# Moving the v pass's loads of stored activations from SP's queue to ScalarE's

## What was changed

The function `gate_load`, which loads one step's stored activations, leaves SP's program and is written into ScalarE's. Steps 0 and 1 are loaded there ahead of the gelu of u step 62, steps 2 and 3 after the store of u step 63, and each later one two steps ahead, behind ScalarE's own work of the step. SP keeps the v chunks and the loads of `wg`.

```diff
@@ -491,15 +491,6 @@
             for par in range(2):
                 sp.dma_start(wg[par][:, :, :, :], wd_i[:, :, 4 * par:4 * par + 4, :]).then_inc(s_e[f"wg{par}"], 16)
 
-            def gate_load(s0, i=0):
-
-                par = s0 % 2
-                if s0 < 2:
-                    sp.wait_ge(s_u[f"st{par}"], 16)
-                else:
-                    sp.wait_ge(s_e["wa"], 2 * (s0 - 1) + 8 * i)
-                sp.dma_start(gin[par], gd[s0 + 4 * i]).then_inc(s_e[f"ga{par}"], 16)
-
             def spread_load(s0, i=0):
 
                 par = (s0 // 2) % 2
@@ -507,22 +498,17 @@
                 sp.dma_start(wg[par][:, :, :, :], wd_i[:, :, bass.ds(2 * s0 + 8 * i, 4), :]
                              ).then_inc(s_e[f"wg{par}"], 16)
 
-            gate_load(0)
             load(sp, C_V, A["v_l"][0])
             load(sp, C_V + 1, A["v_l"][1])
-            gate_load(1)
             load(sp, C_V + 2, A["v_l"][2])
             for par in range(2):
                 sp.wait_ge(s_u[f"st{par}"], 16 * (PEER_STEPS // 2))
             with sp.Fori(0, PEER_STEPS // 4 - 1) as i:
                 for q in range(4):
                     load(sp, C_V + 3 + q + 4 * i, A["v_l"][4 * i + q + 3], C_V + 3 + q)
-                    gate_load(2 + q, i)
                     if q % 2 == 1:
                         spread_load(3 + q, i)
-            gate_load(PEER_STEPS - 2)
             load(sp, C_V + PEER_STEPS - 1, A["v_l"][PEER_STEPS - 1])
-            gate_load(PEER_STEPS - 1)
 
             sp.dma_start(poolw[:, :], A["pool_l"]).then_inc(ld_const, 16)
 
@@ -811,6 +797,13 @@
                         unit_gelu(W_END + q, m, i)
                     unit_store(W_END + q, i)
 
+            def gate_load(s0, i=0):
+
+                par = s0 % 2
+                if s0 >= 2:
+                    act.wait_ge(s_e["wa"], 2 * (s0 - 1) + 8 * i)
+                act.dma_start(gin[par], gd[s0 + 4 * i]).then_inc(s_e[f"ga{par}"], 16)
+
             def peer_act(s0, i=0, has_split=True):
 
                 if has_split and s0 >= 2:
@@ -823,18 +816,30 @@
 
             for s in range(PEER_STEPS - 4, PEER_STEPS):
                 split_hi(act, C_PEER + s + 2)
+                if s == PEER_STEPS - 2:
+                    act.wait_ge(s_w["prod"], TD // 4)
+                    for m in range(2):
+                        act.wait_ge(s_u[f"st{m}"], 16)
+                        gate_load(m)
                 for m in range(2):
                     if s == PEER_STEPS - 1:
                         peer_act(m)
                     unit_gelu(s, m)
                 unit_store(s)
+                if s == PEER_STEPS - 1:
+                    for m in range(2):
+                        act.wait_ge(s_u[f"st{m}"], 32)
+                        gate_load(2 + m)
             split_hi(act, C_V + 2)
             split_hi(act, C_V + 3)
             act.wait_ge(s_g["used"], ROUNDS)
             act.activation(row_act[:, :], row_act[:, :], ACT.Gelu).then_inc(s_g["gelu"], 1)
+            for par in range(2):
+                act.wait_ge(s_u[f"st{par}"], 16 * (PEER_STEPS // 2))
             with act.Fori(0, PEER_STEPS // 4 - 1) as i:
                 for q in range(4):
                     peer_act(2 + q, i)
+                    gate_load(4 + q, i)
             for s in range(PEER_STEPS - 2, PEER_STEPS):
                 peer_act(s, has_split=s + 2 < PEER_STEPS)
```

## The program it belongs to

```python
def peer(h, w_query, sub_keys, expert_u, expert_v):
    ...                                     # top 16 experts per head and token: indices ib, gates gb
    def one_block(args):
        xb, ib, gb = args
        u = expert_u[ib]
        a = jax.nn.gelu(jnp.einsum('thkd,td->thk', u, xb).astype(jnp.float32), approximate=False)
        w = (gb * a).astype(expert_v.dtype)
        return jnp.einsum('thk,thkd->td', w, expert_v[ib])
```

## The kernel as it stood

| | us |
|---|---|
| median of 3 runs | 2954.36 |
| the profiled execution, its own time | 2943.87 |
| its span in the trace | 2942.1 |
| TensorE busy | 2740.6 (93%) |
| VectorE busy | 2237.4 (76%) |
| ScalarE busy | 950.0 (32%) |
| GpSimd busy | 385.4 (13%) |
| first and last `wa` product (L1476) starts | 1221.4 and 1753.5 |
| SP's share of the chain that ended last (SPq) | 0% |

### Its profile

One profiled execution on the slowest core, in us unless ns is written; L12 is line 12 of the kernel. 1 busy time (PEld: TensorE's weight loads), 2 busy tenths in 40 slices (PEclk: granted clock), 3 DMA queues, 4 the chain that ended last, 5 costly groups with the idle time before them and its releaser, 6 DMA issues.

```text
span 2942.1 us, 38559 instructions
## 1 busy us (share of the span) xinstructions
PE 2740.6 (93%) x13661; PEld 2338.5 (79%) x13661; DVE 2237.4 (76%) x3584; ACT 950.0 (32%) x1238; POOL 385.4 (13%) x275
## 2 busy tenths in 40 slices
PE   6987789997999999999999997999999987999998
PEld 5653457897999999999999994888877832788886
DVE  6467747999899977678888878778786465577786
ACT  3221433342444433333333322222233254322222
POOL 0000000013122244333333330000000000000000
PEclk9986899999999999999999997999999998999998
DMA  5235002256787799999999970223222200132221
GB/s 220 92 111 179 33 29 74 88 210 208 263 297 294 289 356 364 353 340 355 340 348 349 345 281 36 93 86 107 86 79 100 87 14 1 52 106 93 98 102 51
DMA packets 159036, 515.54 MB, mean 175 GB/s; under 512 B 11744, under 2 KB 77664, under 8 KB 127328
## 3 DMA queue, kind: packets, MB, share of 16 engines
q1 hardware_dynamic: 109840, 326.62, 31.3%
q0 software_dynamic: 36864, 134.23, 12.6%
q10 hardware_dynamic: 12240, 53.48, 4.5%
HBM read 461.86 MB, written 52.43 MB: 175 GB/s over the span
## 4 chain that ended last, share of the span: by engine, by line
PE 73%; DVE 17%; DMA 4%; issue 2%; ACT 2%; POOL 0%; SPq 0%; DVEq 0%; ACTq 0%
PE ps L379 21%; PE ps L383 21%; PE ps L382 21%; PE ps L2086 3%; DVE sb_wL L349 2%; DMA sb_stage<-w_ada_l 1%; DMA sb_rows<-u_rows,sb_row_at 1%; PE ps L264 1%; PE ps L2273 1%; DVE sb_stats L1714 1%; DMA sb_stage<-v_l 1%; DVE sb_rows L1322 1%; PE ps L2016 1%; DVE sb_ada_sum L1181 1%; PE ps L1805 1%
## 5 line engine op out<-in xcount | busy, mean ns | idle before, releaser
L379 PE MATMUL ps<-sb_hL,sb_wH 128*128 128x512 f32 (+1 forms) x2240 | 839.3, 375 | 36.3 <-DVE sb_wL L349 18.8
L383 PE MATMUL ps<-sb_hH,sb_wH 128*128 128x512 f32 (+1 forms) x2240 | 821.8, 367 | 0.0
L382 PE MATMUL ps<-sb_hH,sb_wL 128*128 128x512 f32 (+1 forms) x2240 | 821.2, 367 | 0.0
L349 DVE TENSOR_TENSOR sb_wL<-sb_stage,sb_wH 128x2048 fp32r<-128x2048 f32 (+2 forms) x256 | 536.7, 2099 | 200.6 <-ACT sb_wH L344 199.7
L344 ACT ACTIVATE sb_wH<-sb_stage 128x2048 fp32r<-128x2048 f32 (+2 forms) x256 | 445.5, 1757 | 321.3 <-PE ps L379 168.5
L379 PEld LDWEIGHTS ps<-sb_hL,sb_wH 128*128 128x128 f32 x2240 | 424.4, 189 | 95.8 <-issue 24.8
L382 PEld LDWEIGHTS ps<-sb_hH,sb_wL 128*128 128x128 f32 x2240 | 424.3, 189 | 54.3 <-issue 6.0
L383 PEld LDWEIGHTS ps<-sb_hH,sb_wH 128*128 128x128 f32 x2240 | 423.7, 189 | 50.4
L379 PE MATMUL ps<-sb_waL,sb_wH 128*128 128x384 f32 x1024 | 346.5, 338 | 10.0 <-issue 5.5
L382 PE MATMUL ps<-sb_waH,sb_wL 128*128 128x384 f32 x1024 | 345.4, 337 | 0.0
L383 PE MATMUL ps<-sb_waH,sb_wH 128*128 128x384 f32 x1024 | 345.3, 337 | 0.0
(11 more groups left out here) (350 smaller groups left out, 3272.9 us busy)
## 6 DMA issues: line engine op xcount, KB each, us to landing
sb_stage<-u_l SPq DMA_DIRECT2D x64, 1024.0 KB
sb_stage<-v_l SPq DMA_DIRECT2D x64, 1024.0 KB
sb_stage<-up_l SPq DMA_DIRECT2D x44, 1024.0 KB
g_scratch<-sb_ga ACTq DMA_DIRECT2D x64, 384.0 KB
w_scratch<-sb_wst ACTq DMA_DIRECT2D x12, 2048.0 KB, 8.9
sb_wg<-w_scratch SPq DMA_DIRECT2D x32, 768.0 KB
sb_scr<-g_scratch SPq DMA_DIRECT2D x64, 384.0 KB
sb_stage<-down_l SPq DMA_DIRECT2D x44, 512.0 KB
```

The source lines that it names most:

```text
L349: dve.tensor_tensor(wL[k % SLOTS][:, 0:n], stage[k % STAGES][:, 0:n], wH[k % SLOTS][:, 0:n], ALU.subtract).then_inc(w_split, 1)
L379: m = pe.matmul(dst, lh, rl, start=first, stop=False)
L382: pe.matmul(dst, ll, rh, start=False, stop=False)
L383: return pe.matmul(dst, lh, rh, start=False, stop=last)
```

## Expected

The prediction took the v pass to be bound by TensorE, not transfers; about 2 us at the entry and 1 to 2 us at the exit gave 2954.4 - 3 = 2951 us, range 2941 to 2961.

## Measured

The kernel needs nearly the same time, 0.24% less.

The changed kernel took 2941.83 us (median of 20 runs, 2931.76 to 2950.93) and the kernel before 2948.22 us (median of 20 runs, 2942.55 to 2956.54; the 2954.36 us above is that of the first three). The ratio is 0.9976 with a 95% interval of 0.9965 to 0.9986: faster by 0.24%, some 6 to 7 us. The profiled execution took 2936.59 us, its span is 2934.7 us.

What follows compares the result with a forecast made beforehand.

Steps and rivals of the forecast that it cites:

- the two terms of the sum: Savings credited at the v pass's seams: about 2 us at the entry, 1 to 2 us at the exit, together about 3.
- The loop has nothing to win: In the v loop: TensorE is busy throughout, gate loads only change issuing queue, bytes stay the same; no gain.
- About 2 us at the entry, since the first v chunk goes out earlier: V pass entry: without the 384 KB gate load ahead, the first v chunk leaves earlier; about 2 us off TensorE's 5.45 us gap.
- late gate loads as the way to the slow side: Entry: gate loads 0 and 1, issued after ScalarE's first split, might land 6 us late, doubling the gap; about 2960 us.
- 1 to 2 us at the exit: V pass exit: pool weights and first FFN chunk leave earlier, competing less with the last row gathers; 1 to 2 us saved.

## Looking back

### Why the prediction came true in the time, and where its steps failed

The forecast was 2951 us, 3 us under the kernel before, in a range of 2941 to 2961. Measured were 2941.83 us, 0.24% (0.14 to 0.35%) under the kernel before: the right side, twice the size, at the edge of the range. The forecast counted from 2954.4 us, the median of three runs; over 20 runs the kernel before took 2948.22 us, so about 6 of the 9 us between forecast and time are the base. That the side came out right is in part luck: of the two terms of the sum the first had the wrong sign, and the second was so much too small that it made up for it.

**The main cause is the order of transfers at the exit of the v pass.** In each of its 64 steps the v pass loads 1 MB of the expert table (a v chunk) and the step's stored activations (a gate load); VectorE makes `wa` of the activations and their gates, and TensorE multiplies it with the chunk. Behind its loop the kernel before issued gate load 62, which waits for the `wa` of step 60, ahead of v chunk 63, and gate load 63 ahead of the pool weights and the first chunk of the feed-forward layer (FFN) that follows. SP issues in program order, so a load that was ready stood behind one that was not: v chunk 63 left 8.06 us after the load ahead of that pair, in the changed kernel 0.59 us. Taking the gate loads out of that queue undid both. Two runs show it. With the gate loads left on SP's queue and only the exit reordered, the kernel took 2939.45 us against 2948.51 us before (ratio 0.9956, 0.9941 to 0.9971). With the gate loads on ScalarE's queue and SP made to wait at the exit as before, it took 2946.05 us (0.9992, 0.9979 to 1.0005), no longer to be told from the kernel before; TensorE's idle time at the exit was 5.29 us in its trace, 4.97 in the kernel before and 0.30 in the changed one.

**"The loop has nothing to win": right.** In both traces TensorE is busy for 100 of 100 us with 579 matmuls at a granted clock of 1.00. The second queue as such brought nothing that could be measured; the interval of the run with the exit held back leaves room for up to 6 us. The Trainium skill, DMA: Bandwidth & Descriptors, section Issuing engines are not separate DMA queues, says that issuing from several engines saves only the time that a sequencer takes to start a transfer. By that rule the change is worth nothing where SP has time to spare, and the run with the exit held back (0.9992) agrees; what the change saved at the exit was not the issue but the wait in front of it.

**"About 2 us at the entry, since the first v chunk goes out earlier": wrong in sign.** The 2 us were put down to 384 KB of transfer, which at the 327 to 347 GB/s of the kernel before take about 1.2 us. The chunk did land earlier: ScalarE waited 7.12 us for it and not 7.88. But the next step of the chain was not the chunk. VectorE works in order, and ahead of the second split and the first `wa` stand the last dot products of the u pass with rows that GpSimd gathers from the expert table; VectorE now waited 4.32 us for the last gather, where before it was 0.39. TensorE's gap went from 5.45 to 9.80 us. The forecast had named late gate loads as the way to the slow side; the entry did get slower, but through the gathers, as the `wa` product did not wait at all. The first two gate loads were issued at 1208.49 into a stretch in which the DMA engines are busy throughout (share 1.01 from 1160 to 1215 us), and GpSimd's issue of the last gather took 2.90 us; it took 2.85 us in the kernel with the exit held back, which also has those two loads on ScalarE's queue, and 0.94 us in the four that have them on SP's. So these loads may well be what delayed the gather, but that is not shown: with the two put back on SP's queue the gap was still 7.89 us and the time, 2941.55 us, not to be told from that of the change. What made the rest of the gap is open.

**"1 to 2 us at the exit": the right place, mis-sized.** The forecast had the pool weights and the FFN chunk leave earlier and so compete less with the last gathers. The idle time of TensorE there fell from 2.23 + 2.74 to 0.30 us, by 4.67 us. The forecast put all of it down to row gathers; but the 2.23 us were v chunk 63, sent at 1725.54 and waited for by ScalarE for 6.44 us, and a reading of SP's own queue over these 20 us would have told so. The other term that was missing is the clock behind a gap: in the 4 us behind the first TensorE started 16 matmuls and not 25, about 1.4 us more, and behind the second 13 matmuls took 3.35 us, where by the changed kernel's 27 in 4 us they need 1.9, again about 1.4 us. Together 4.67 + 1.4 + 1.4 is about 7.5 us.

**What the pair of traces can't settle.** From the end of the u pass to the start of the last product of the v pass the changed kernel's trace is 1.8 us shorter (552.4 and 550.6 us): the exit's 7.5 us less about 6 us that the entry lost (4.35 us by its gap, and 1.6 us by 13 matmuls behind a second, later gap that took 3.69 us instead of 2.1). The spans differ by 7.4 us; the rest lies before and behind the v pass, where no instruction changed. One trace of each is therefore no measure of the total, and the attribution above rests on the runs. The run with the exit held back warns of the same: with the entry of the change and the exit of the kernel before, its v pass is 3.3 us longer than that of the kernel before by their traces, yet its median lies 2.5 us under the kernel before. What made good the entry's loss in the times is open.

### What to carry to other kernels

Before loads are moved to another queue, read the order in which the old one issues them at the ends of a loop: a transfer that is ready behind one that waits is mended by reordering lines. The whole exit reordered on one queue took 0.44% off the kernel's time here, the change with its second queue 0.24%, with intervals that overlap; the last v chunk alone moved ahead gave a ratio of 0.9986 (0.9969 to 1.0004), which is not told from nothing. Follow a gap of the busiest engine to the transfer that ended it and then to the moment when it was issued. And count with a gap the slow matmuls behind it, some 1.4 us for each of the two gaps of 2 to 3 us at the exit here; in one of the six traces a gap of 2.58 us was followed by none.

### What the runs showed of the hardware that was not expected

The v loop ran at one of two paces in the six traces, at a granted clock of 1.00 in both. The kernel before, the change and the kernel with the exit held back start 579 matmuls in 100 us; the other three start 567 or 568. The window of the kernel with the whole exit reordered on SP's queue:

```profile
1300.00:1400.00 100.00, 100.00 (x568) 100.00 (x567) 79.79 (x84) 33.64 (x36) 33.87 (x23) 1.00 0.94 340
```

It is 2% of the loop, about 10 us over the 64 steps, more than the change gained, and it goes neither with the queue of the gate loads nor with the order at the exit. In the u pass (1060 to 1160 us) all six traces have 579. What sets it was not tried. It may be much of why runs of the kernel before and of the changed one lie 14 to 19 us apart: the three executions traced at the quicker pace took 0.5 to 5.2 us less than their kernel's median, the three at the slower one 1.7 to 7.2 us more, as if the pace changed from one execution to another. The times alone don't show which pace a run had, so part of the differences between the medians above may be the pace.

GpSimd also took longer to issue the row gathers of the v pass in two of the six traces: on average 1617 ns in the change and 1609 ns with the exit held back, against 1450 to 1463 ns in the three kernels with all gate loads on SP's queue. It is not the queue of the gate loads in the loop that does it: with only the first two put back on SP's queue, and all later ones still on ScalarE's, the mean was 1479 ns. What sets it is open.
